# A two-block transformer on one core: nine instead of six pairs of feed-forward tiles by seven half products, with h parked in DRAM meanwhile

## The chip, the core and the metric

The kernel runs on one NeuronCore of a Trainium2 chip. The metric is device microseconds of one execution. TensorE (PE) multiplies; its weight loads are listed apart (PEld). VectorE (DVE) and ScalarE (ACT) do elementwise work, GpSimd (POOL) sets up constants and issues DMAs of its own queue, and SyncE (SP) issues the weight loads. Each engine works through its own list in order and waits on semaphores.

## The reference

512 tokens of width 1024 go through two blocks. The first has two layers of feed-forward, hybrid mixer, feed-forward; the second has one mixer of state-space and linear-recurrent branches and one feed-forward. So there are five feed-forwards, each with 2816 hidden columns (22 tiles of 128):

```python
def _swiglu(x, w_gate, w_up, w_down):
    hid = jax.nn.silu(jnp.einsum('bsd,df->bsf', x, w_gate)) * jnp.einsum('bsd,df->bsf', x, w_up)
    return jnp.einsum('bsf,fd->bsd', hid, w_down)
...
h = h + 0.5 * _swiglu(_rmsnorm(h, ffn1_norm[l]), ffn1_w_gate[l], ffn1_w_up[l], ffn1_w_down[l])
```

All is fp32 in and out.

## The kernel before, in words

**Numbers.** Each fp32 operand is split into a high part and a low part (fp32r). A product is three matmuls (mm3, L928 to L930): high by high, low by high, high by low. A weight tile goes by SP's DMA into one of four raw buffers, ACT writes its high part (L1579), DVE subtracts for the low part (L2226). Splits run three units ahead of the product that uses them; a unit is a raw tile of up to 1024 columns.

**A feed-forward** (`ffn`) computes 22 gate and 22 up products, then 8 down products (add_h_all). A plain product is 8 x 3 matmuls with 512 moving columns (all tokens), into one of two PSUM banks; in the first feed-forward two more banks are lent. DVE takes the result (gate: L2494, up: L2501), ACT applies Silu, ACT and DVE write the hidden tile's high and low parts (L1767, L2504). The normed rows live in `hn` (8 blocks of 128 features, high and low, 512 tokens each), the residual in `h` (8 blocks), the hidden tiles in slots 0 to 43.

**Seven half products.** For a pair of tiles listed in SEVEN, one matrix (gate or up) is done as a two by two block product with seven multiplications instead of eight: the blocks are the pair's two tiles by two halves of the 1024 features, and the tokens are halved. A group of seven (`seven_products`) runs in the order A1, E3, B2, A12, C1, B22, C4, each of 4 x 3 matmuls with 256 moving columns. Four of the seven use sums of token halves (`turned(1)` for E3, `turned(2)` for B2, `turned(0)` for C1, `turned(3)` for B22); the others use quarters of hn: rows 0 to 3 by tokens 0 to 255, rows 4 to 7 by both halves. DVE adds the weights' quarters (sums_of, L2232 to L2237), which takes three and a half splits a group rather than two. In `after`, DVE takes the results: A12 (L2249 gate, L2252 up), c22 and c21 (L2256, L2262), c2 (L2266, L2269) and, after C4, c1 (L2274, L2276).

**Where the sums come from.** Beside the first two pairs, which are plain, nine steps (`halves_step`) make differences of halves of h and turn them into the four operands: d, x, t3, t2, t4 on DVE, high parts on ACT (L1625, L1630), low parts on DVE (L2316, L2329). They are let in by `beside`: each half of a tile (one call for two of its eight blocks) adds the pace to a running amount, and each whole unit of it lets one step in; the fraction is carried into the mixers. The four operands lie in slots 28 to 43, which are the hidden tiles of pairs 7 to 10, so pairs after 7 are plain; the scratch (F_D, F_X, F_3, F_2, F_4) lies in slots 12 to 21. Before, SEVEN has pairs 2 to 7, pair 4 with its gate alone.

**The end of a feed-forward.** TensorE's `banks_back` (L1013) waits for c1 of the last group, then the down products follow (22 x 3 matmuls of 512 columns each, three weight units each). After each down product DVE multiplies and adds to h (L2474, L2477), and `new_tile` writes hn of the next stage.

**POOL's program** (`pool_program`) issues constants and, within the mixers, zeroes tiles and moves blocks and rows through DRAM; all of it is in one order, with waits on marks of the mixer.

Of the kernel before, what the change touches and what calls it, by code (L numbers as in the profile page):

```python
# [8 lines left out]
F = mybir.dt.float32  # L9
R = mybir.dt.float32r  # L10
ACT = mybir.ActivationFunctionType
ALU = mybir.AluOpType

T = 512
# [64 lines left out]
F_T, F_D, F_X, F_3, F_2, F_4, F_PACE = (28, 32, 36, 40), 12, 14, 16, 18, 20, 0.6  # L79
# [3 lines left out]
SEVEN = {p: (up,) for p, up in ((2, True), (3, True), (4, False), (5, True), (6, True), (7, True))}  # L83
# [49 lines left out]
class Kernel:  # L133


    def __init__(self, nc, ins, out, ctx):
# [40 lines left out]
        self.ft_v, self.ft_a = steps("ft_v", "d x t3 t2 l1 t4 l3 l2 l4"), steps("ft_a", "h1 h3 h2 h4")  # L177
# [68 lines left out]
        self.h = [place(f"h{i}", T) for i in range(8)]  # L246
# [46 lines left out]
    def turned(self, n):  # L293
        return self.slot(F_T[n], 2, R), self.slot(F_T[n] + 2, 2, R)
# [52 lines left out]
class Program:  # L347
# [219 lines left out]
    def seven_products(self, f, i, hid):  # L567
        self.begin_product(None)
        a = self.free[0]
        for n in range(7):  # L570
            self.half_product(n, a)
            self.between(n, a, i, hid)
            if n == A1:
                self.end_pair()
            if n in (E3, A12, B22, C4):
                if n == A12:
                    self.made()
                self.u += 1
                self.split_ahead(n)
# [343 lines left out]
class Tensor(Program):  # L923
# [92 lines left out]
    def half_product(self, n, a):  # L1016
# [23 lines left out]
        for j in range(4):  # L1040
# [3 lines left out]
            else:  # L1044
                hi, lo = k.turned(moving)
                s = slice(256 * j, 256 * j + 256)
# [503 lines left out]
class Scalar(Program):  # L1550
# [67 lines left out]
    def halves_step(self, f, n):  # L1618
# [8 lines left out]
        elif n in (3, 5, 6):  # L1627
            name, at, x, scale = {3: ("3", 1, F_3, 1.0), 5: ("2", 2, F_2, -1.0), 6: ("4", 3, F_4, -1.0)}[n]
            self.wait_ge(*k.ft_v.at(f, "t" + name))
            e.activation(k.turned(at)[0][:, :], k.slot(x, 2)[:, :], ACT.Copy, scale=scale).then_inc(*k.ft_a.up(f, "h" + name))  # L1630

# [560 lines left out]
class Vector(Program):  # L2192
# [91 lines left out]
    def halves_step(self, f, n):  # L2284
# [27 lines left out]
        elif n == 4:  # L2312
            self.wait_ge(*k.ft_a.at(f, "h1"))
# [5 lines left out]
        elif n == 5:  # L2319
            self.wait_ge(*k.ft_v.at(f, "t2"))  # L2320
            for j in range(4):
                m = e.scalar_tensor_tensor(out=t4[:, at[j]], in0=k.h[j + 4][:, one], scalar=col(j + 4), in1=t2[:, at[j]],
                                           op0=ALU.mult, op1=ALU.subtract)
            m.then_inc(*k.ft_v.up(f, "t4"))
        else:
            name, to, t, scale = (("3", 1, t3, 1.0), ("2", 2, t2, -1.0), ("4", 3, t4, -1.0))[n - 6]
# [3 lines left out]
                                   op0=ALU.mult, op1=ALU.subtract).then_inc(*k.ft_v.up(f, "l" + name))  # L2330

# [136 lines left out]
    def add_h(self, i, scale, f=None):  # L2468
# [3 lines left out]
        if f is not None:  # L2472
            g = k.tmp(0)
# [922 lines left out]
```

## Time and profile before

| | us |
|---|---|
| median of 3 runs | 3229.08 (3227.15 to 3229.86) |
| the profiled execution's own time | 3232.4 |
| its span, first to last instruction | 3230.5 |
| TensorE busy | 3167.1 (98%) |
| VectorE busy | 2025.7 (63%) |
| ScalarE busy | 1457.1 (45%) |

Busy time of TensorE is modelled: matmuls overlap, so one matmul's length in the list is longer than the pace at which they start. Where the pace matters, starts are compared. Times in the rows are microseconds from the span's start. The five feed-forwards' seven-product runs begin at 63, 773, 1125, 1835 and 2907 us.

### The profile page before, as it was taken

The numbers are of one execution on the slowest core, as the hardware profiler recorded it, in microseconds if no ns is written. First come the engines' busy times: TensorE is split into PE (matmuls) and PEld (weight loads), VectorE is DVE, ScalarE is ACT, GpSimd is POOL, SyncE is SP. The second block draws the span as 40 slices with busy tenths as digits, with TensorE's granted clock in tenths as the row PEclk, the third lists the DMA queues.
The fourth block names the chain that finished last, engine by engine and source line by source line (L and its number), as shares of the span: only waits on it lengthen the run. The fifth ranks groups of instructions, "written<-read, shape, count | busy, mean of one in ns | idle before, by whom it ended". The sixth has DMA issues, their size and how long they took to land.

```text
span 3230.5 us, 43458 instructions
## 1 busy us (share of the span) xinstructions
PE 3167.1 (98%) x17020; PEld 2697.5 (83%) x17020; DVE 2025.7 (63%) x3095; ACT 1457.1 (45%) x2145; POOL 71.0 (2%) x137
## 2 busy tenths in 40 slices
PE   9999999999999999999999999999999999999998
PEld 7988876788988899887678898888888888889987
DVE  7853565767843686346575785467766687468633
ACT  5542335454532454233545553346445476345422
POOL 0000000100000000000010000000000000000000
PEclk9999999999999999999999999999999999999999
DMA  4333322122333233332211233332322223323331
GB/s 142 105 110 95 97 82 75 34 69 85 102 113 99 87 98 117 95 97 88 69 46 43 92 105 115 97 104 92 105 92 82 87 91 102 106 85 99 118 91 66
DMA packets 102746, 296.80 MB, mean 92 GB/s; under 512 B 15440, under 2 KB 26464, under 8 KB 102544
## 3 DMA queue, kind: packets, MB, share of 16 engines
q1 hardware_dynamic: 96336, 277.91, 27.2%
q0 software_dynamic: 5344, 14.02, 1.6%
q8 instruction: 137, 2.24, 0.3%
q10 hardware_dynamic: 864, 2.10, 0.2%
q14 instruction: 65, 0.53, 0.1%
HBM read 291.03 MB, written 2.95 MB: 91 GB/s over the span
## 4 chain that ended last, share of the span: by engine, by line
PE 85%; DVE 7%; ACT 5%; issue 2%; DMA 1%; POOL 0%; DVEq 0%; ACTq 0%; POOLq 0%
PE ps L928 26%; PE ps L930 26%; PE ps L929 26%; PE ps L937 2%; ACT wh L1579 1%; DVE wl L2226 1%; DVE mf L2539 1%; ACT L1559 1%; PE ps L942 1%; PE ps L1460 1%; PE ps L1307 1%; PE ps L1340 1%; PE ps L1456 0%; PE ps L1390 0%; ACT mf L2140 0%
## 5 line engine op out<-in xcount | busy, mean ns | idle before, releaser
L1579 ACT ACTIVATE wh<-raw 128x1024 fp32r<-128x1024 f32 (+3 forms) x634 | 621.9, 982 | 1105.6 <-PE ps L930 1063.2
L2226 DVE TENSOR_TENSOR wl<-raw,wh 128x1024 fp32r<-128x1024 f32 (+3 forms) x634 | 716.0, 1129 | 512.2 <-ACT wh L1579 508.8
L928 PE MATMUL ps<-hnh,wh 128*128 128x512 f32 (+1 forms) x2492 | 918.8, 369 | 6.9 <-DVE hnl L2345 3.3
L929 PE MATMUL ps<-hnl,wh 128*128 128x512 f32 (+1 forms) x2492 | 904.5, 363 | 0.0
L930 PE MATMUL ps<-hnh,wl 128*128 128x512 f32 (+1 forms) x2492 | 904.3, 363 | 0.0
L928 PE MATMUL ps<-mr,wh 128*128 128x512 f32 (+1 forms) x2180 | 758.4, 348 | 0.9 <-DVE mr L2844 0.5
L930 PE MATMUL ps<-mr,wl 128*128 128x512 f32 (+1 forms) x2180 | 755.3, 346 | 0.0
L929 PE MATMUL ps<-mr,wh 128*128 128x512 f32 (+1 forms) x2180 | 754.9, 346 | 0.0
L928 PEld LDWEIGHTS ps<-hnh,wh 128*128 128x128 f32 x2492 | 473.7, 190 | 86.4 <-issue 11.4
L930 PEld LDWEIGHTS ps<-hnh,wl 128*128 128x128 f32 x2492 | 473.2, 190 | 74.0
L929 PEld LDWEIGHTS ps<-hnl,wh 128*128 128x128 f32 x2492 | 473.9, 190 | 71.8 <-issue 2.7
L928 PEld LDWEIGHTS ps<-mr,wh 128*128 128x128 f32 x2180 | 413.1, 189 | 51.9 <-issue 2.5
L930 PEld LDWEIGHTS ps<-mr,wl 128*128 128x128 f32 x2180 | 412.9, 189 | 51.5
L929 PEld LDWEIGHTS ps<-mr,wh 128*128 128x128 f32 x2180 | 413.1, 190 | 49.8
L1559 ACT ACT_TABLE_LOAD x110 | 141.1, 1283 | 2.7 <-PEq L3390 0.7
L2539 DVE SCALAR_TENSOR_TENSOR mf<-mf,col,mf 128x511 f32<-128x511 f32 x174 | 130.1, 747 | 4.4 <-ACT mf L2116 1.4
L2501 DVE TENSOR_TENSOR mf<-mf,ps 128x512 f32<-128x512 f32 x60 | 41.2, 687 | 128.4 <-PE ps L930 128.4
L928 PE MATMUL ps<-wh,hnh 128*128 128x256 f32 (+1 forms) x256 | 88.8, 347 | 1.5 <-DVE wl L2226 1.5
L930 PE MATMUL ps<-wh,hnl 128*128 128x256 f32 (+1 forms) x256 | 86.3, 337 | 0.0
L929 PE MATMUL ps<-wl,hnh 128*128 128x256 f32 (+1 forms) x256 | 86.1, 336 | 0.0
L2474 DVE SCALAR_TENSOR_TENSOR mf<-ps,mf 128x512 f32<-128x512 f32 x40 | 27.7, 692 | 89.7 <-PE ps L930 89.7
L2494 DVE TENSOR_TENSOR mf<-ps,mf 128x512 f32<-128x512 f32 x50 | 34.5, 690 | 72.1 <-PE ps L930 72.0
(343 smaller groups left out, 2826.4 us busy)
## 6 DMA issues: line engine op xcount, KB each, us to landing
raw<-in_w_in SPq DMA_DIRECT2D x140, 512.0 KB, 3.4
raw<-in_ffn_w_gate SPq DMA_DIRECT2D x87, 512.0 KB, 3.5
raw<-in_ffn_w_up SPq DMA_DIRECT2D x87, 512.0 KB, 4.2
raw<-in_ffn_w_down SPq DMA_DIRECT2D x64, 512.0 KB, 3.5
raw<-in_w_ffn_in SPq DMA_DIRECT2D x44, 512.0 KB, 3.5
raw<-in_ffn_w_down SPq DMA_DIRECT2D x32, 384.0 KB, 3.1
raw<-in_w_out SPq DMA_DIRECT2D x32, 256.0 KB, 2.7
mf<-cs_rows POOLq DMA_DIRECT2D x32, 256.0 KB, 3.8
```

The source lines that it names most:

```text
L928: self.e.matmul(out, ah, bh, start=start, stop=False, skip_group_check=shared)
L929: self.e.matmul(out, ah, bl, start=False, stop=False, skip_group_check=shared)
L930: m = self.e.matmul(out, al, bh, start=False, stop=stop, skip_group_check=shared)
L937: m = self.e.matmul(out[:, 128 * c:128 * c + 128], a, b, start=True, stop=True)
L942: m = self.e.transpose(out[:, n * j:n * j + n], x, ident)
L1307: m = self.e.matmul(k.ps[bank][:, at:at + w], k.slot(kk + p)[pr, 128 * jt:128 * jt + 128], k.slot(q + p)[pr, 128 * jt:T], start=True, stop ...
L1559: self.e.preload_act_table_set(self.held)
L1579: self.e.activation(k.spl[k.spl_of[u]][0][:, 0:n], x[:, 0:n], ACT.Copy).then_inc(k.w_hi, 1)
L2226: self.e.tensor_tensor(lo[:, 0:n], x[:, 0:n], hi[:, 0:n].bitcast(F), ALU.subtract).then_inc(k.w_lo, 1)
L2494: self.e.tensor_tensor(k.tmp(i % 2)[:, :], k.ps[self.made_in[-back]][:, :], k.rs[:, :], ALU.mult).then_inc(k.took, 1)
L2501: e.tensor_tensor(g[:, :], g[:, :], self.bank()[:, :], ALU.mult).then_inc(k.took, 1)
L2539: self.e.scalar_tensor_tensor(out=s[:, d:T], in0=x[:, 0:T - d], scalar=w(n), in1=s[:, d:T], op0=ALU.mult, op1=ALU.add).then_inc(*V.up(c, f ...
```

## The change

SEVEN now lists pairs 2 to 10, gate and up both. The operands move: sums 1 and 2 (`turned(1)`, `turned(2)`) into the place of h, sum 3 (`moving(3, j)`) into the second token half of hn's blocks 0 to 3, which no half product reads; sum 0 stays in slots, now 40 to 43. h goes to DRAM and comes back (`swap_h`, issued by POOL): out once d is made, back once the last group's c1 is written. ACT's high parts of sums 1 and 2 wait for the copy out, DVE's residual additions for the copy back. t4 is made before the low part of sum 0; sum 3's high and low parts are written in the first group, behind A1; the pace is 0.7. The diff:

```diff
@@ -76,11 +76,11 @@
 S_W, S_S, S_LO, S_DD, S_EC, S_SQ = (33, 34, 35, 8), 36, 37, 41, 43, 44
 L_Y, L_U, L_YL, L_UH, L_R, L_I = (17, 21, 25, 37, 13), (29, 31), (33, 35), 9, 41, 43
 OUT_T, H_ROWS, LAST_H = 100, 44, 44
-F_T, F_D, F_X, F_3, F_2, F_4, F_PACE = (28, 32, 36, 40), 12, 14, 16, 18, 20, 0.6
+F_1, F_D, F_X, F_3, F_2, F_4, F_PACE = 40, 12, 14, 16, 18, 20, 0.7
 F_GAIN = (("ffn1_norm", 0), ("ffn2_norm", 0), ("ffn1_norm", 8), ("ffn2_norm", 8), ("norm2_w_2", 0))
 
 
-SEVEN = {p: (up,) for p, up in ((2, True), (3, True), (4, False), (5, True), (6, True), (7, True))}
+SEVEN = {p: (True,) for p in range(2, 11)}
 PLAIN, OF_3, OF_24, OF_1 = range(4)
 A1, E3, B2, A12, C1, B22, C4 = range(7)
 L_GATE, L_HI, L_LO = (35, 36), (9, 10, 11, 12, 41, 42, 43, 44), (29, 30, 31, 32, 33, 34, 35, 36)
@@ -174,7 +174,7 @@
         self.ffn_s, self.ffn_a, self.ffn_v, self.ffn_h = (steps(n, x) for n, x in (("ffn_s", "silu"), ("ffn_a", "hi"), ("ffn_v", "lo"), ("ffn_h", "rs")))
         self.add_v, self.se_p = steps("add_v", "s3 s1 s2 s4"), steps("se_p", "a1 b2 c1")
         self.se_a, self.se_v = steps("se_a", "b c e s"), steps("se_v", "c22 c21 c2 c1")
-        self.ft_v, self.ft_a = steps("ft_v", "d x t3 t2 l1 t4 l3 l2 l4"), steps("ft_a", "h1 h3 h2 h4")
+        self.ft_v, self.ft_a = steps("ft_v", "d x t3 t2 t4 l1 l3 l2 l4"), steps("ft_a", "h1 h3 h2 h4")
 
         self.sp_a, self.sp_v = steps("sp_a", "abs exp ln inv"), steps("sp_v", "u m ratio rest out")
         self.zeroed, self.row_a, self.row_v = sem("zeroed"), sem("row_hi"), sem("row_lo")
@@ -243,7 +243,12 @@
             self.at += -(-width * 4 // 64) * 64
             return t
 
-        self.h = [place(f"h{i}", T) for i in range(8)]
+        self.h_base = self.at
+        self.h_all = place("h", 8 * T)
+        self.h = [self.h_all[:, T * i:T * i + T] for i in range(8)]
+        self.h_sums = [nc.alloc_sbuf_tensor_at(f"hs{i}", [128, 1024], R, offset=self.h_base + 4096 * i) for i in range(4)]
+        self.h_save = nc.dram_tensor("h_save", (128, 8 * T), F).ap()
+        self.h_out, self.h_back = sem("h_out"), sem("h_back")
         self.hn_base = self.at
         self.hn = [(place(f"hnh{i}", T, R), place(f"hnl{i}", T, R)) for i in range(8)]
         self.raw = [place(f"raw{i}", 1024) for i in range(NRAW)]
@@ -291,7 +296,13 @@
         return self.raw[r % NRAW], self.raw_in[r % NRAW], 16 * (r // NRAW + 1)
 
     def turned(self, n):
-        return self.slot(F_T[n], 2, R), self.slot(F_T[n] + 2, 2, R)
+        return (self.slot(F_1, 2, R), self.slot(F_1 + 2, 2, R)) if n == 0 else self.h_sums[2 * n - 2:2 * n]
+
+    def moving(self, n, j):
+
+        if n == 3:
+            return [x[:, 256:512] for x in self.hn[j]]
+        return [x[:, 256 * j:256 * j + 256] for x in self.turned(n)]
 
     def part(self, i, h):
 
@@ -572,6 +583,8 @@
             self.between(n, a, i, hid)
             if n == A1:
                 self.end_pair()
+                if i == 2 * min(SEVEN) and not hid:
+                    self.halves_step(f, 9)
             if n in (E3, A12, B22, C4):
                 if n == A12:
                     self.made()
@@ -1042,8 +1055,8 @@
                 hi, lo = k.hn[j if n == A1 else j + 4]
                 s = slice(256, 512) if n == C4 else slice(0, 256)
             else:
-                hi, lo = k.turned(moving)
-                s = slice(256 * j, 256 * j + 256)
+                hi, lo = k.moving(moving, j)
+                s = slice(0, 256)
             up = None
             if j == 3:
                 up = k.se_p.up(w, {A1: "a1", B2: "b2", C1: "c1"}[n])[0] if n in (A1, B2, C1) else k.unit_done
@@ -1624,10 +1637,16 @@
                 s = slice(256 * j, 256 * j + 256)
                 m = e.activation(k.turned(0)[0][:, s], k.slot(F_D, 2)[:, s], ACT.Copy, scale=k.cl(gain, g + j))
             m.then_inc(*k.ft_a.up(f, "h1"))
-        elif n in (3, 5, 6):
-            name, at, x, scale = {3: ("3", 1, F_3, 1.0), 5: ("2", 2, F_2, -1.0), 6: ("4", 3, F_4, -1.0)}[n]
-            self.wait_ge(*k.ft_v.at(f, "t" + name))
+        elif n in (6, 7):
+            name, at, x, scale = (("3", 1, F_3, 1.0), ("2", 2, F_2, -1.0))[n - 6]
+            self.wait_ge(*k.ft_v.at(f, "t4"))
+            self.wait_ge(k.h_out, 16 * (f + 1))
             e.activation(k.turned(at)[0][:, :], k.slot(x, 2)[:, :], ACT.Copy, scale=scale).then_inc(*k.ft_a.up(f, "h" + name))
+        elif n == 9:
+            self.wait_ge(k.unit_done, self.u)
+            for j in range(4):
+                m = e.activation(k.moving(3, j)[0], k.slot(F_4, 2)[:, 256 * j:256 * j + 256], ACT.Copy, scale=-1.0)
+            m.then_inc(*k.ft_a.up(f, "h4"))
 
     def ffn_silu(self, f, i):
         k = self.k
@@ -2310,24 +2329,31 @@
                                            op0=ALU.mult, op1=ALU.add)
             m.then_inc(*k.ft_v.up(f, "t2"))
         elif n == 4:
+            self.wait_ge(*k.ft_v.at(f, "t2"))
+            for j in range(4):
+                m = e.scalar_tensor_tensor(out=t4[:, at[j]], in0=k.h[j + 4][:, one], scalar=col(j + 4), in1=t2[:, at[j]],
+                                           op0=ALU.mult, op1=ALU.subtract)
+            m.then_inc(*k.ft_v.up(f, "t4"))
+        elif n == 5:
             self.wait_ge(*k.ft_a.at(f, "h1"))
             hi, lo = k.turned(0)
             for j in range(4):
                 m = e.scalar_tensor_tensor(out=lo[:, at[j]], in0=d[:, at[j]], scalar=col(j), in1=hi[:, at[j]].bitcast(F),
                                            op0=ALU.mult, op1=ALU.subtract)
             m.then_inc(*k.ft_v.up(f, "l1"))
-        elif n == 5:
-            self.wait_ge(*k.ft_v.at(f, "t2"))
-            for j in range(4):
-                m = e.scalar_tensor_tensor(out=t4[:, at[j]], in0=k.h[j + 4][:, one], scalar=col(j + 4), in1=t2[:, at[j]],
-                                           op0=ALU.mult, op1=ALU.subtract)
-            m.then_inc(*k.ft_v.up(f, "t4"))
-        else:
-            name, to, t, scale = (("3", 1, t3, 1.0), ("2", 2, t2, -1.0), ("4", 3, t4, -1.0))[n - 6]
+        elif n in (7, 8):
+            name, to, t, scale = (("3", 1, t3, 1.0), ("2", 2, t2, -1.0))[n - 7]
             hi, lo = k.turned(to)
             self.wait_ge(*k.ft_a.at(f, "h" + name))
             e.scalar_tensor_tensor(out=lo[:, :], in0=t[:, :], scalar=scale, in1=hi[:, :].bitcast(F),
                                    op0=ALU.mult, op1=ALU.subtract).then_inc(*k.ft_v.up(f, "l" + name))
+        elif n == 9:
+            self.wait_ge(*k.ft_a.at(f, "h4"))
+            for j in range(4):
+                hi, lo = k.moving(3, j)
+                m = e.scalar_tensor_tensor(out=lo, in0=t4[:, at[j]], scalar=-1.0, in1=hi.bitcast(F),
+                                           op0=ALU.mult, op1=ALU.subtract)
+            m.then_inc(*k.ft_v.up(f, "l4"))
 
     def multiply_tokens(self, banks, half, j):
         pass
@@ -2471,6 +2497,7 @@
         b = k.ps[self.made_in[-1]]
         if f is not None:
             g = k.tmp(0)
+            self.wait_ge(k.h_back, 16 * (f + 1))
             self.e.scalar_tensor_tensor(out=g[:, :], in0=b[:, :], scalar=scale, in1=k.rs[:, :],
                                         op0=ALU.mult, op1=ALU.mult).then_inc(*k.ffn_h.up(8 * f + i, "rs"))
             self.wait_ge(*k.ffn_h.at(8 * f + i, "rs"))
@@ -3123,6 +3150,15 @@
     e.wait_ge(k.stored, 64)
 
 
+def swap_h(k, e, f):
+
+    e.wait_ge(*k.ft_v.at(f, "d"))
+    e.dma_start(k.h_save, k.h_all[:, :]).then_inc(k.h_out, 16)
+    e.wait_ge(*k.se_v.at(2 * len(SEVEN) * (f + 1) - 1, "c1"))
+    e.wait_ge(k.h_out, 16 * (f + 1))
+    e.dma_start(k.h_all[:, :], k.h_save).then_inc(k.h_back, 16)
+
+
 def pool_program(k, e):
 
     e.dma_start(k.cst[:, 0:NEARLY], k.I["consts"][:, 0:NEARLY]).then_inc(k.loaded["ident"], 16)
@@ -3149,6 +3185,7 @@
         at = COLS[name][0]
         e.dma_start(k.gate_bias[32 * s:32 * s + 4, :], k.I["cols"][0:4, at:at + 2]).then_inc(k.loaded["gate"], 16)
     for l in range(2):
+        swap_h(k, e, 2 * l)
         e.wait_ge(k.unit_done, k.marks["small"][l])
         e.memset(k.slot(M_EM, dt=R)[:, :].bitcast(F), 0.0).then_inc(k.zeroed, 1)
         e.memset(k.slot(M_NG, dt=R)[:, :].bitcast(F), 0.0).then_inc(k.zeroed, 1)
@@ -3186,6 +3223,7 @@
                         k.slot(D_BLK, 2)[:, 256 + 256 * s:512 + 256 * s]).then_inc(k.blk_back[s], 16)
         e.wait_ge(k.blk_zero, 2 * (l + 1))
         k.set_blocks(e, l, 1, D_X, k.blk_x)
+        swap_h(k, e, 2 * l + 1)
     e.wait_ge(*k.sr_v.at(0, "cs"))
     for g in range(4):
         e.dma_start(k.cs_rows[g].rearrange("c j i -> j c i"),
@@ -3197,6 +3235,7 @@
                 e.wait_ge(*k.g_p.at(g - (n < 4), f"v{(n + 4) % 8}"))
             rows = k.cs_rows[g, n // 2, 4 * (n % 2):4 * (n % 2) + 4, :].rearrange("j i -> (j i)")
             e.dma_start(k.slot(S_W[n % 4])[:, :], rows.partition_broadcast(128)).then_inc(k.w_in[n % 4], 16)
+    swap_h(k, e, 4)
 
 
 def plan_units(ins):
```

## Rows read from the trace of the kernel before

**Rows 1.** The page: busy time by engine, the granted clock in 40 slices.
```profile
PE 3167.1 (98%) x17020; PEld 2697.5 (83%) x17020; DVE 2025.7 (63%) x3095; ACT 1457.1 (45%) x2145; POOL 71.0 (2%) x137
...
PEclk9999999999999999999999999999999999999999
```

**Rows 2.** The page: the chain that ended last, by engine and by line.
```profile
PE 85%; DVE 7%; ACT 5%; issue 2%; DMA 1%; POOL 0%; DVEq 0%; ACTq 0%; POOLq 0%
PE ps L928 26%; PE ps L930 26%; PE ps L929 26%; PE ps L937 2%; ACT wh L1579 1%; DVE wl L2226 1%; DVE mf L2539 1%; ACT L1559 1%; PE ps L942 1%; PE ps L1460 1%; PE ps L1307 1%; PE ps L1340 1%; PE ps L1456 0%; PE ps L1390 0%; ACT mf L2140 0%
```

**Rows 3.** Timeline of PE, third feed-forward: start, length (us), what.
```profile
1186.59 0.28 PE L928 MATMUL ps<-hnh,wh 128*128 128x256 f32 x1
...
1247.07 0.40 PE L928 MATMUL ps<-hnh,wh 128*128 128x512 f32 x1
...
1312.37 0.39 PE L928 MATMUL ps<-mr,wh 128*128 128x512 f32 x1
```

**Rows 4.** Those two stretches: length, PE busy (instructions), granted clock, DMA share, GB/s.
```profile
1186.60:1247.10 60.50, 60.50 (x506) 1.00 0.34 107
1247.10:1312.40 65.30, 65.30 (x291) 1.00 0.34 107
```

**Rows 5.** Stretches of an up and a gate group: PE, PEld, DVE, ACT, POOL busy.
```profile
1206.70:1216.80 10.10, 10.10 (x86) 10.10 (x85) 9.94 (x16) 6.13 (x11) 0.00 (x0) 1.00 0.34 105
1216.80:1226.90 10.10, 10.10 (x86) 10.10 (x85) 8.82 (x14) 6.13 (x11) 0.00 (x0) 1.00 0.32 105
```

**Rows 6.** Timeline of DVE at the end of six groups.
```profile
1247.05 1.23 DVE L2226 TENSOR_TENSOR wl<-raw,wh 128x1024 fp32r<-128x1024 f32 x1
1248.19 0.41 DVE L2276 TENSOR_TENSOR mf<-mf,ps 128x256 f32<-128x256 f32 x1
```

**Rows 7.** Timelines, second feed-forward: the first group; two steps of the sums.
```profile
740.12 1.71 ACT L1625 ACTIVATE mr<-mf,col 128x256 fp32r<-128x256 f32 x4 [1.84 <-DVE mf L2294]
...
747.92 1.67 DVE L2316 SCALAR_TENSOR_TENSOR mr<-mf,col,mr 128x256 fp32r<-128x256 f32 x4
...
772.65 0.28 PE L928 MATMUL ps<-hnh,wh 128*128 128x256 f32 x1
...
774.29 0.37 ACT L1595 ACTIVATE ps<-ps 128x256 f32<-128x256 f32 x1 [0.33 <-PE ps L930]
...
778.61 0.42 DVE L2249 TENSOR_TENSOR mf<-ps,mf 128x256 f32<-128x256 f32 x1 [0.44 <-PE ps L930]
```

**Rows 8.** Timeline of DVE, second feed-forward: d and x.
```profile
738.66 1.43 DVE L2294 TENSOR_TENSOR mf<-h 128x256 f32<-128x256 f32 x4
740.00 1.14 DVE L2298 TENSOR_SCALAR mf<-h,col 128x256 f32<-128x256 f32 x4
```

**Rows 9.** Timeline of PE, second feed-forward: the second pair's gate product starts.
```profile
750.24 0.50 PE L928 MATMUL ps<-hnh,wh 128*128 128x512 f32 x1 [0.44 <-DVE mf L2494]
750.58 0.40 PE L929 MATMUL ps<-hnl,wh 128*128 128x512 f32 x1
```

**Rows 10.** DMA issues of POOL's queue; then the span's last 8.5 us by stretch.
```profile
mf<-in_ret POOLq DMA_DIRECT2D x8, 256.0 KB, 4.0
...
mf<-in_rope POOLq DMA_DIRECT2D x2, 576.0 KB, 4.0
...
3222.00:3230.50 8.50, 0.00 (x0) 0.00 (x0) 2.49 (x7) 2.19 (x3) 0.00 (x0) 0.58 0.62 247
```

**Rows 11.** Timeline of DVE, second feed-forward: the first residual addition.
```profile
974.89 0.69 DVE L2474 SCALAR_TENSOR_TENSOR mf<-ps,mf 128x512 f32<-128x512 f32 x1 [2.12 <-PE ps L930]
...
976.23 1.22 DVE L2226 TENSOR_TENSOR wl<-raw,wh 128x1024 fp32r<-128x1024 f32 x1
```

**Rows 12.** A wait in a dense stretch; granted clock around it and in a mixer.
```profile
2641.33 0.47 PE L928 MATMUL ps<-hnh,wh 128*128 128x512 f32 x1 [1.55 <-DVE wl L2226]
...
2636.00:2646.00 10.00, 8.45 (x38) 1.00 0.37 124
468.00:476.00 8.00, 6.32 (x21) 0.79 0.21 68
```

## The prediction

> **What bounds the kernel now.** I read the page first, then the chain, then the feed-forward stretches at close range. TensorE is busy 98% of the span at full granted clock [rows 1], and 85% of the chain that ended last is its own work, three quarters of the span on the three lines of the split product alone [rows 2]. So time changes only if TensorE gets fewer or shorter matmuls, or is made to wait. Its matmuls follow each other at a fixed pace. One stretch holds six seven-product groups, then six plain pairs of products: the first 256-column matmul starts at 1186.59, the first 512-column one after them at 1247.07, the first of the down product at 1312.37 [rows 3]. That is 60.48 us for 6 x 84 = 504 matmuls (120 ns each) and 65.30 us for 12 x 24 = 288 (226.7 ns each). The busy counts of the two stretches fit (506 and 291, each with a few of the neighbours), and TensorE has no idle time in either [rows 4]. Hence a group of seven half products costs 60.48/6 = 10.08 us, and the two plain products that it replaces 65.30/6 = 10.88 us.
>
> **The exchange.** A feed-forward has 44 gate and up products. Before: 11 groups and 22 plain products. After: pairs 2 to 10, both matrices, 18 groups and 8 plain products. So 7 more groups in each of 5 feed-forwards, 35 x (10.88 - 10.08) = **-28.1 us**. A quarter of the saving of an eighth in columns is lost because a 256-column matmul takes 120 ns, more than half of 226.7. The weight loads are the nearest reason: PEld is busy all of 10.10 us in a group [rows 5]. The Trainium skill (TensorE: Matmul & The Clock Gate, Back-to-back issue gap) gives 262 and 518 cycles at full clock for 256 and 512 columns, 109 and 216 ns; by that a group would save 1.19 us and the sum would be near 3196 us. The rows here are the same instructions, 55 groups of them, and speak against it: chance 0.01.
>
> **Do the other engines carry it?** A group costs VectorE more (four sums, three and a half splits). It is busy 9.94 us of 10.10 in an up group and 8.82 in a gate group [rows 5], 18.8 of 20.2 a pair: it keeps up, with 1.4 us spare in each pair. Before, pair 4's plain up product gave a rest after 5 groups, and a run was 6 at most; after it is 18. A lag would have to grow for this to matter, and none does over 5 or 6 groups: TensorE has no gap. I put it at 0.
>
> **The end of the run.** After the last C4 TensorE waits (banks_back, L1013) for VectorE's last product, c1. Before, three plain pairs lay between, and the wait cost nothing; that cover is gone. At the end of six groups C4 ends at 1247.07, VectorE is still in a split, and c1 (L2276) runs from 1248.19 to 1248.60 [rows 6]: 1.53 us later. What follows is plain tiles there and down tiles now, with the same splits, so the lag should stay. With 0.1 us to pass the semaphore and 0.1 to get going again (in [rows 9] 0.34 us pass between the first two matmul starts after a wait, against 0.23): 1.7 us, 5 times, **+8.5 us**. Bounds: 0.4 (the instruction alone) to 3 us (two splits ahead of it), +2 to +15. I take the row, as it is the same place.
>
> **The moved sums.** The fourth sum's high and low halves leave the plain stretch for the first group, 4 ACT and 4 VectorE instructions of 256 columns, by like rows 1.71 and 1.67 us [rows 7]. In the second feed-forward the group starts at 772.65; ACT is free at 774.7, so the high halves are done by 776.4, the low ones by 778.1. B22, which needs them, is the sixth of seven half products and starts at 772.65 + 5 x 1.44 = 779.85. VectorE's A12 product slips from 778.61 to about 779.1 [rows 7]; VectorE catches up in its spare time. 0, at most 0.5 us x 5.
>
> **The steps at pace 0.7.** Due steps are pace x half-tile calls, the fraction carried on. In the second feed-forward d, x and t3 now run beside up 0; t2 and t4 beside gate 1; l1 and the first copy beside up 1. Gate 1's product, for which TensorE idles 0.44 us today [rows 9], then has 3.3 us of steps ahead of it rather than 5.0: a gain of at most 0.6 us, perhaps 1.2 in all, which I don't count. The carried fraction also shifts the mixers' side work by under a step: 0.4 becomes 0.8 in the first mixer, 0.2 in the second, and stays 0.2 for the last block. No row prices it; a step is 1 to 2 us on VectorE, so -4 to +4 us, taken as 0.
>
> **h to DRAM.** New: 2 MB out and 2 MB back in each feed-forward, issued by POOL. Out starts after d (740.09 in the second feed-forward, [rows 8]). ACT's high halves of sums 3 and 2 now wait for it; behind them on ACT stand weight splits, and behind them on VectorE the low halves and then the product that frees up 1's bank (L2501). TensorE needs that bank at up 2, 750.24 + 5.44 = 755.7. From landing to a free bank: 1.06 (high half) + 1.22 (low) + 0.68 + 0.2 = 3.2 us, so it must land by 752.5, 12.4 us after d. Price of 2 MB: no row has it whole. The near end is the output, 2 MB by four transfers inside the last 8.5 us [rows 10]; the far end takes eight times a 256 KB load of POOL's queue, 8 x 4.0 = 32 us. But 576 KB on that queue take the same 4.0 us [rows 10], so size weighs little, and I take 8.5 + 0.5 for the issue: landing at 749.1, cost 0. In the first feed-forward four banks are in turn, so the room is larger.
>
> Back: POOL issues it at the last c1; VectorE waits for it before the first residual addition, 66 x 0.2267 = 15.0 us later. Behind that wait stand a bank and the split of the third down tile's first unit (976.23, [rows 11]), needed two products, 29.9 us, after the start. With 2.7 us of additions and split it may land 27 us after c1. Cost 0. POOL itself is held until then, but its next work waits for the mixer anyway. SP's weight loads use the same 16 DMA engines; four raw buffers, and a DMA share of a third [rows 5], leave room.
>
> **The sum.** -28.1 + 8.5 = -19.6 us. Against the profiled execution (3232.4 us, span 3230.5 and 1.9 around it) 3212.8; the median of the runs shown, 3229.08, is 3.3 lower: **3209.5 us**.
>
> **Rivals.**
> *Slower: POOL's copies are slow.* No transfer of POOL's queue shown here is larger than 576 KB [rows 10], and both copies are asked for while VectorE is busy. At the far price, 32 us, out lands 20 us late in four feed-forwards and back 5.5 late in five: 80 + 27 - 19.6 = +87, 3316 us. It decides from about 17 us for 2 MB: 5 us late x 4 eats the gain. Against it stand the 4.0 us of 576 KB. The Trainium skill (SBUF — State Buffer, the box on DVE blocking DMA under "two separate sides") says that POOL cannot write descriptors while VectorE runs a two-port operation, which one-input fp32 operations can be. Here that could only be x (TENSOR_SCALAR, right behind d, 1.1 us, [rows 8]), an estimated 1.1 us; no run here shows it. Chance 0.06.
> *Out somewhat late*, 13 to 17 us beside weight loads: up to 5 x 4, 3212 to 3229. Chance 0.1.
> *The clock falls after the idle time at the end.* It did where TensorE worked in bits (0.79 granted in 468 to 476), but a wait of 1.55 us in a dense stretch left it at 1.00 [rows 12], at 2.4 GHz. If it fell for 3.4 us each time at half speed: 5 x 1.7 = 8.5, 3218. Chance 0.08.
> *The change does only its arithmetic*, the end's wait being covered: 3201. Chance 0.04.
>
> **The numbers.** Forecast 3209.5, chance 0.71. Its own bounds (mixers 4 either way, entry 2.5, end wait -6.5 to +6.5, seldom all together) give 3202 to 3217; with the clock and part of the late case 3202 to 3220. 0.2% is 6.5 us, about what a measurement of this kernel can tell from no change. Faster by more (under 3222.6): forecast, clock, bare arithmetic and half of the late case, 0.88; same 0.06; slower 0.06.
>
> **What would show it.** 90 groups of 84 matmuls at 120 ns; 18 of them in a row without a gap; a wait of L928 for L2274/L2276 near 1.5 us five times; the copies landing under 12 us; no wait of TensorE for L2501 or L2474. Wrong if 256-column matmuls slow down on h's place, if gaps appear inside the run, or if ACT sits long on the copy out.

## The result, and the profile after

The changed kernel takes 3197.23 us (median of 4 runs, 3196.08 to 3197.51); the kernel before, beside it, 3228.80 (4 runs, 3227.15 to 3229.86). The ratio is 0.9901, 95% interval 0.9889 to 0.9913: 31.6 us saved, where 19.6 were forecast and the range ended at 3202. The profiled execution took 3197.38, its span is 3195.6.

The page after, busy time by engine, the granted clock in 40 slices, and the DMA issues of POOL's queue (median us to landing last); it answers to [rows 1] and [rows 10]:

```profile
PE 3133.7 (98%) x18280; PEld 2730.9 (85%) x18280; DVE 2197.0 (69%) x3425; ACT 1560.8 (49%) x2370; POOL 77.0 (2%) x147
...
PEclk9999999999999999999999999999999999999999
...
h_save<-h POOLq DMA_DIRECT2D x5, 2048.0 KB, 7.6
h<-h_save POOLq DMA_DIRECT2D x5, 2048.0 KB, 9.9
```

TensorE is still the bound, with 1260 more and shorter matmuls and 33 us less busy time; VectorE went from 63 to 69%. Windows of the changed kernel, second feed-forward (start and end, length; busy time and instructions of PE, PEld, DVE, ACT and POOL; granted clock; DMA share; GB/s): the run of 18 groups of seven, then the gap between its last matmul and the down product:

```profile
756.79:938.23 181.44, 181.44 (x1514) 181.39 (x1512) 166.56 (x251) 110.87 (x183) 0.00 (x0) 1.00 0.34 105
...
938.23:939.39 1.16, 0.16 (x2) 0.00 (x0) 1.11 (x2) 0.91 (x1) 0.00 (x0) 1.00 0.67 239
```

The run has 1512 matmuls (two of the 1514 counted are its neighbours) in 181.44 us, 120.0 ns each and 10.08 us a group, without an idle moment and at full granted clock. To see where the rest went, both traces are cut at the same places, and the stretches (worked out from matmul starts in the two timelines) are set side by side. Some 0.5 us at the entry of each run, the same in both, stands in no row:

| stretch, us | before | after | times | sum of the differences |
|---|---|---|---|---|
| start to the first run | 62.7 | 61.3 | 1 | -1.3 |
| run of seven-product groups (before: with pair 4's plain up product) | 121.77 | 181.44 | 5 | +298.3 |
| last C4 to the down product | 65.31 | 1.16 to 1.26 | 5 | -320.6 |
| down product (66 x 8 matmuls; the last one only to the part shown) | 119.68 | 119.83 | 5 | +0.7 |
| down to next run, with mixer 1 | 402.2 | 392.0 | 1 | -10.2 |
| down to next run, no mixer between (second to third feed-forward) | 45.40 | 46.63 | 1 | +1.2 |
| down to next run, with mixer 2 | 402.9 | 400.1 | 1 | -2.8 |
| down to next run, with the last block's mixer | 764.5 | 764.3 | 1 | -0.3 |

Together -35.0, the difference of the spans (3230.5 and 3195.6). The profiled execution before (3232.4) lies 3.6 over the median here, hence 31.6 between the medians. Each feed-forward changes by 59.66 - 64.14 + 0.15 = -4.33 us, so the exchange with its end wait is -21.7, near the -19.6 of the forecast. The other 13.4 are almost all in the three stretches with a mixer (-13.3), whose code the change doesn't touch; by the medians, some 10 are left for them.

### The profile page after: what moved, and what is told of

Same layout as the page of the kernel before. It is cut to its first block, busy times and chain, and to the rows that moved or that the text cites. A ratio compares the mean times of both kernels' runs of the same rounds, so it can differ in the third digit from the quotient of the medians.

```text
span 3195.6 us, 46644 instructions
## 1 busy us (share of the span) xinstructions
PE 3133.7 (98%) x18280; PEld 2730.9 (85%) x18280; DVE 2197.0 (69%) x3425; ACT 1560.8 (49%) x2370; POOL 77.0 (2%) x147
## 4 chain that ended last, share of the span: by engine, by line
PE 85%; DVE 8%; ACT 5%; issue 2%; DMA 0%; POOL 0%; DVEq 0%; ACTq 0%
PE ps L941 26%; PE ps L943 25%; PE ps L942 25%; DVE wl L2245 2%; PE ps L950 2%; ACT wh L1592 1%; DVE mf L2566 1%; PE ps L955 1%; ACT L1572 1%; PE ps L1473 1%; PE ps L1320 1%; PE ps L1353 1%; PE ps L1469 0%; ACT mf L2159 0%; PE ps L1403 0%
## 5 line engine op out<-in xcount | busy, mean ns | idle before, releaser
L941 PE MATMUL ps<-hnh,wh 128*128 128x256 f32 (+1 forms) x2712 | 918.9, 339 | 8.5 <-DVE mf L2521 2.4
L943 PE MATMUL ps<-hnh,wl 128*128 128x256 f32 (+1 forms) x2712 | 905.8, 334 | 0.0
L942 PE MATMUL ps<-hnl,wh 128*128 128x256 f32 (+1 forms) x2712 | 905.6, 334 | 0.0
L941 PE MATMUL ps<-mr,wh 128*128 128x512 f32 (+1 forms) x1660 | 611.8, 369 | 6.3 <-DVE mf L2295 5.1
L943 PE MATMUL ps<-mr,wl 128*128 128x512 f32 (+1 forms) x1660 | 608.2, 366 | 0.0
L942 PE MATMUL ps<-mr,wh 128*128 128x512 f32 (+1 forms) x1660 | 607.8, 366 | 0.0
L941 PEld LDWEIGHTS ps<-mr,wh 128*128 128x128 f32 x1660 | 313.3, 189 | 58.3 <-DVE mf L2295 6.1
L942 PEld LDWEIGHTS ps<-mr,wh 128*128 128x128 f32 x1660 | 313.3, 189 | 49.6
L941 PE MATMUL ps<-hs,wh 128*128 128x256 f32 x720 | 203.8, 283 | 0.0
L942 PE MATMUL ps<-hs,wh 128*128 128x256 f32 x720 | 203.8, 283 | 0.0
L943 PE MATMUL ps<-hs,wl 128*128 128x256 f32 x720 | 203.8, 283 | 0.0
L941 PEld LDWEIGHTS ps<-hs,wh 128*128 128x128 f32 x720 | 138.2, 192 | 0.0
L942 PEld LDWEIGHTS ps<-hs,wh 128*128 128x128 f32 x720 | 138.2, 192 | 0.0
L943 PEld LDWEIGHTS ps<-hs,wl 128*128 128x128 f32 x720 | 138.2, 192 | 0.0
```

The source lines that it names most:

```text
L941: self.e.matmul(out, ah, bh, start=start, stop=False, skip_group_check=shared)
L942: self.e.matmul(out, ah, bl, start=False, stop=False, skip_group_check=shared)
L943: m = self.e.matmul(out, al, bh, start=False, stop=stop, skip_group_check=shared)
```

## The experiments

### The pace, in either kernel

What the change alters for a mixer is the fraction of a step with which it begins, since `beside` carries it on: with pace 0.6 the three mixers begin with 0.4, 0.4 and 0.2, with 0.7 with 0.8, 0.2 and 0.2. The first run puts the old pace into the changed kernel, the second the new pace into the kernel before. Each run below had the kernel before measured beside it (medians 3228.7 to 3229.6), so runs taken at different times can be compared.

```diff
-F_1, F_D, F_X, F_3, F_2, F_4, F_PACE = 40, 12, 14, 16, 18, 20, 0.7
+F_1, F_D, F_X, F_3, F_2, F_4, F_PACE = 40, 12, 14, 16, 18, 20, 0.6
```

> The changed kernel with the old pace of 0.6, nothing else. Theory 1 (the unforeseen 13 us are the fraction of a step that the feed-forward's pace carries into the mixers: 0.8 and 0.2 now, 0.4 and 0.4 with pace 0.6): the first mixer's stretch takes 402 us again, the second's 403, the whole about 3210. Theory 2 (they come from the rest of the change: the copies, the new places, the order of steps): both stretches stay at 392 and 400, the whole at 3197.

Measured 3203.86 (3203.23 to 3205.87; 0.9919 of before, 0.9904 to 0.9934): 6.6 more than the changed kernel, half of what the first theory expected (3210). The stretch of mixer 1 is back at 399.9, and the one between the second and third feed-forward, which holds only the prologue (the two plain pairs with the nine steps), at 45.40. Mixer 2 stays at 400.1, so fractions of 0.4 and 0.2 are alike there; the 402 and 403 that were expected are the stretches of the kernel before, and why those are longer is taken up under what stays open.

```diff
-F_T, F_D, F_X, F_3, F_2, F_4, F_PACE = (28, 32, 36, 40), 12, 14, 16, 18, 20, 0.6
+F_T, F_D, F_X, F_3, F_2, F_4, F_PACE = (28, 32, 36, 40), 12, 14, 16, 18, 20, 0.7
```

> The kernel before with the pace 0.7, nothing else: the mixers begin with the fractions 0.8 and 0.2 as in the changed kernel. Theory 1 (carried fraction): 3229 - 13 = 3216, with the mixers' stretches at 392 and 400. Theory 2 (rest of the change): 3229, stretches at 402 and 403.

Measured 3217.55 (3215.47 to 3220.12; 0.9958, 0.9942 to 0.9975): one digit makes the kernel before 12.0 us shorter than it is beside it (3229.55), with no exchange, no copy and no moved sum. Mixer 1 falls to 392.3.

What is gained there can be read off. Windows of mixer 1's stretch, first of the kernel before, then of the changed one, then of the changed one with pace 0.6:

```profile
369.99:772.17 402.18, 382.57 (x1991) 309.00 (x1990) 262.25 (x455) 190.96 (x305) 23.03 (x40) 0.98 0.22 69
```

```profile
364.34:756.32 391.98, 377.99 (x1992) 306.58 (x1990) 260.67 (x454) 190.00 (x304) 23.63 (x41) 0.99 0.24 76
```

```profile
364.61:764.47 399.86, 379.85 (x1992) 307.66 (x1990) 260.94 (x454) 190.02 (x304) 23.66 (x41) 0.99 0.24 75
```

The same matmuls (1991 and 1992 recorded): from the first to the second, 5.6 us less idle time (402.18 - 382.57 = 19.6 against 14.0) and 4.6 less busy time, which is time at half clock (0.98 and 0.99 granted). One place shows both. Kernel before, timelines of DVE and of PE, then windows, one around them and one from the wait's end on:

```profile
530.73 1.23 DVE L2226 TENSOR_TENSOR wl<-raw,wh 128x1024 fp32r<-128x1024 f32 x1 [2.92 <-ACT wh L1579]
531.88 2.32 DVE L2539 SCALAR_TENSOR_TENSOR mf<-mf,col,mf 128x511 f32<-128x511 f32 x3
534.11 0.75 DVE L2782 TENSOR_TENSOR mf<-ps,mf 128x256 f32<-128x256 f32 x2
...
535.00 4.53 PE L1390 MATMUL ps<-mf,mf 128*64 128x512 f32 x16 [3.84 <-DVE mf L2782]
```

```profile
529.00:537.00 8.00, 4.16 (x16) 2.31 (x16) 4.71 (x7) 4.13 (x6) 0.00 (x0) 0.79 0.21 68
...
535.00:540.50 5.50, 5.50 (x19) 2.72 (x20) 0.52 (x1) 0.60 (x1) 0.00 (x0) 0.50 0.01 3
```

The same work in the changed kernel, in the same two views:

```profile
515.31 1.02 DVE L2809 TENSOR_TENSOR mf<-ps,mf 128x384 f32<-128x384 f32 x2
...
517.95 0.75 DVE L2809 TENSOR_TENSOR mf<-ps,mf 128x256 f32<-128x256 f32 x2
...
521.41 2.37 PE L1403 MATMUL ps<-mf,mf 128*64 128x512 f32 x16
```

```profile
518.00:526.00 8.00, 8.00 (x42) 5.52 (x41) 4.91 (x9) 6.17 (x8) 0.00 (x0) 1.00 0.16 38
```

Before, the step that weighs the last scores (L2782) falls behind a weight split, which itself waits for ACT, and three convolution taps. TensorE stands for 3.84 us and then works at 0.50 granted (1.2 GHz): the 16 matmuls of the product take 4.53 us. With 0.8 carried in, the last weighing (L2809 now) comes 10.5 us earlier, counted from the stretch's start (517.95 - 364.34 = 153.6 against 164.1), ahead of that queue: its product (L1403) waits for nothing, the clock stays at 1.00 (2.4 GHz), and the 16 matmuls take 2.37 us. A second wait for L2782, 1.68 us at 470.60 in the kernel before, is gone too; the two make up 5.5 of the 5.6 us. The longer wait is in the traces of all runs at this same product: 3.8 or 3.9 us in every mixer begun with 0.2 or 0.4, 4.2 with 0.05, 5.2 with 0.6, and none in any mixer begun with 0.8, in either kernel.

### The fraction alone

If that is the cause, the fraction can be set by hand. The next run also moves TensorE's wait at the end of the run of groups (a run in the next section does that alone); the others set a value at the start of the two mixers of the first block (`mixer`), in the changed kernel or in the kernel before. What the last block then begins with is carried from there.

```diff
         self.pace = PACE_ROWS
+        self.due = 0.8
```

> The changed kernel with the end wait moved as in e3_end_wait_later, and the fraction of a step set to 0.8 where each mixer begins. The first mixer has 0.8 in the changed kernel by itself (392 us), the second 0.2 (400 us). If the fraction decides, the second mixer's stretch falls to about 392 too, and the whole to 3191 - 8 = 3183. If the second mixer differs for another reason, it stays at 400, and the whole at 3191.

Measured 3179.87 (3179.34 to 3181.82; 0.9848, 0.9831 to 0.9864), 11.4 less than the run without that line (3191.25, below): mixer 2 from 399.5 to 392.2, the last block, to which 0.8 is carried too, from 765.3 to 760.4; this second part had not been expected.

The same line with 0.6, and with 0.05, in the changed kernel:

> The changed kernel with the fraction 0.6 at both mixers' beginning. If the gain comes when side steps fall early enough, 0.6 is between 0.4 (400 us) and 0.8 (392): a stretch at one of the two values, both mixers alike; the whole 3189 (both at 392) or 3205 (both at 400). If the fraction is not what decides, 392 and 400 as before, 3197.

Measured 3213.67 in a single run, outside both values expected: the mixers are near 400 (399.6 and 401.9), but the last block, to which 0.6 is carried, rises to 771.5.

> The changed kernel with the fraction 0.05 at both mixers' beginning: by the fraction's theory both stretches at 400 or worse, the whole at 3205 or more; by the other 3197.

Measured 3211.46 in a single run, as expected. And with 0.8 in the two mixers of the kernel before, whose pace of 0.6 it keeps:

> The kernel before, with its own pace of 0.6, and the fraction set to 0.8 where each mixer begins: nothing of the exchange in it. If the fraction decides, both mixers' stretches fall from 402 and 403 to about 392, the whole from 3229 to about 3209. If the pace itself or the exchange is needed, it stays at 3229.

Measured 3216.28 (3213.91 to 3221.27; 0.9961, 0.9946 to 0.9976): both mixers fall by 9 to 10, but the last block rises to 773.1, because 0.8 in mixer 2 leaves 0.6 to it at this pace. This rise was not expected, and the whole is 7 over the 3209 that was. The two mixers' windows of this run:

```profile
369.22:761.66 392.44, 379.61 (x1991) 308.23 (x1990) 262.09 (x455) 191.39 (x305) 23.02 (x40) 0.99 0.22 71
1421.54:1815.24 393.70, 378.22 (x1992) 306.76 (x1990) 261.81 (x455) 191.38 (x305) 23.02 (x40) 0.99 0.22 71
```

The next run set the pace of the best version back to 0.6:

> The version with the end's wait behind the first down product and the fraction of a step set to 0.8 at each mixer's start, now with the prologue's pace back at 0.6. Theory (the pace costs the mixers only through the fraction it leaves behind, and itself only the prologue): mixers as at 0.7 (392 and 392), the last block as there (760), the stretch between two feed-forwards back from 46.6 to 45.4; total 3177 to 3181, like the 3179.9 of pace 0.7. Rival (a slower pace delays the sums and so the mixers, whatever the fraction): both mixers near 400 again, 3190 or above.

Measured 3188.34 (3186.77 to 3191.08; 0.9871, 0.9855 to 0.9888). The mixers came as the theory has it (391.8 and 394.7), the last block did not: 770.9, 0.6 again, and the whole is 7 over the range expected. The last two runs therefore set 0.8 at the last block's start too (one more line, at `self.pace = PACE_SSM_ROWS`), one in that version, one in the kernel before:

> Pace 0.6, the fraction set to 0.8 at the start of all three mixers (in the run before this the last one still began with 0.6: 0.4 left by the second mixer and 32 calls at 0.6), the end's wait behind the first down product. Theory (the fraction alone decides): the last block falls from 770.9 to the 760.4 of the other run with 0.8, in total 3188.3 - 10.5 = 3178, within 2. Rival (at pace 0.6 the last block is slow for another reason): it stays at 771 and 3188.

Measured 3179.50 (3178.97 to 3180.64; 0.9847, 0.9832 to 0.9861): the last block is at 761.3, and the rival falls. The last block's windows of these two runs, with 0.6 and with 0.8:

```profile
2100.11:2871.02 770.91, 758.62 (x3580) 625.39 (x3579) 518.14 (x838) 405.51 (x572) 20.09 (x37) 1.00 0.31 96
```

```profile
2097.64:2858.93 761.29, 754.81 (x3579) 622.81 (x3578) 518.09 (x838) 404.81 (x571) 20.08 (x37) 1.00 0.31 98
```

> The kernel before, with the fraction set to 0.8 at the start of all three mixers and nothing else. Theory: mixers 392 to 394 as in the run with two of them set, last block 760.4 for 773: 3216.3 - 12.7 = 3203.6, within 3. Against the run beside it, which has pace 0.6 and the same fractions, the exchange of nine for six pairs then stands alone, without the end's wait: 35 x 0.8 = 28.1 us, less up to 1 for the start. If the difference is under 26 or over 30, the exchange is worth something else than its matmuls.

Measured 3208.46 (3205.08 to 3208.93; 0.9932, 0.9916 to 0.9949), 5 over the expectation, though its stretches are as expected (393.3, 392.7, 761.2). The expectation was worked out amiss: it took a stretch of the profiled execution (3221.27) off the median (3216.28); off the profiled execution itself, 12.7 less gives 3208.6. So 20 us of the kernel before lie in one number. Against the run beside it the exchange stands alone: 3208.46 - 3179.50 = 29.0 by the medians, and 5 x (181.43 - 121.77 - 65.31) = -28.25 by the stretches, where 28.1 was forecast.

All these runs together; in brackets the idle time of TensorE in the stretch (length less PE busy, from windows like those above):

| run | fractions | mixer 1 | mixer 2 | last block |
|---|---|---|---|---|
| before | 0.4, 0.4, 0.2 | 402.2 (19.6) | 402.9 (20.9) | 764.5 (8.3) |
| changed | 0.8, 0.2, 0.2 | 392.0 (14.0) | 400.1 (19.2) | 764.3 (9.1) |
| changed, pace 0.6 | 0.4, 0.4, 0.2 | 399.9 (20.0) | 400.1 (20.6) | 763.3 (8.6) |
| before, pace 0.7 | 0.8, 0.2, 0.2 | 392.3 (12.9) | 400.3 (19.6) | 764.6 (9.3) |
| changed, 0.05 | 0.05 in all | 399.7 (20.1) | 405.2 (21.3) | 766.0 (9.6) |
| changed, 0.6 | 0.6 in all | 399.6 (19.3) | 401.9 (19.9) | 771.5 (12.7) |
| before, 0.8 in two | 0.8, 0.8, 0.6 | 392.4 (12.8) | 393.7 (15.5) | 773.1 (13.2) |
| 0.8, pace 0.6 | 0.8, 0.8, 0.6 | 391.8 (13.6) | 394.7 (14.6) | 770.9 (12.3) |
| 0.8 (pace 0.7) | 0.8 in all | 392.5 (13.5) | 392.2 (14.5) | 760.4 (4.6) |
| 0.8, pace 0.6, in all | 0.8 in all | 392.6 (13.4) | 392.4 (14.6) | 761.3 (6.5) |
| before, 0.8 in all | 0.8 in all | 393.3 (12.8) | 392.7 (15.1) | 761.2 (6.4) |

The idle time follows the fraction, whichever kernel it is in. For the mixers it has two levels, 12.8 to 15.5 us at 0.8 and 19.2 to 21.3 at all else (18.6 once, in the run of the next section); in the last block 0.6 is the worst. The busy time varies beside it as time at half clock comes and goes, 377.6 to 380.4 in a mixer at 0.8 and 378.6 to 383.9 at all else. These ranges overlap, and each is read from one profiled execution of a kernel, so the idle time is the firm part of the gain and the share at half clock is not.

### The wait at the end of the run

Timeline of the changed kernel at the end of the second feed-forward's run, DVE and then PE; it answers to [rows 6]:

```profile
937.45 0.69 DVE L2288 TENSOR_TENSOR mf<-mf,mf 128x512 f32<-128x512 f32 x1
938.06 0.95 DVE L2245 TENSOR_TENSOR wl<-raw,wh 128x768 fp32r<-128x768 f32 x1
938.93 0.41 DVE L2295 TENSOR_TENSOR mf<-mf,ps 128x256 f32<-128x256 f32 x1
...
938.11 0.28 PE L943 MATMUL ps<-hnh,wl 128*128 128x256 f32 x1
939.39 0.50 PE L941 MATMUL ps<-mr,wh 128*128 128x512 f32 x1 [1.01 <-DVE mf L2295]
939.73 0.40 PE L942 MATMUL ps<-mr,wh 128*128 128x512 f32 x1
```

The wait is where it was forecast, but 1.16 us long (1.26 once) and 0.15 more in the down product, not 1.7: the split ahead of c1 is now the third unit of a down tile, 768 columns in 0.95 us where [rows 6] show 1024 in 1.23. The next run moves the wait behind the first down product, which needs none of the banks that c1 reads:

```diff
-        self.wait_ge(*self.k.se_v.at(self.w - 1, "c1"))
+        self.back = self.k.se_v.at(self.w - 1, "c1")
...
     def add_h(self, i, scale, f=None):
+        if self.back is not None:
+            self.wait_ge(*self.back)
+            self.back = None
```

> The changed kernel, with TensorE's wait for the last c1 moved behind the first down product, whose bank it does not touch. If the wait at the run's end costs what the trace shows (1.17 us from C4's end to the down product, against 0 for an unbroken row, and 0.15 to get going), 5 x 1.2 to 1.3 = 6 us less: 3191. Rival: another wait takes its place there (the down weights' low parts, the last hidden tiles), and the time stays within 1 us of 3197.

Measured 3191.25 (3190.74 to 3192.01; 0.9879, 0.9864 to 0.9894), 6.0 less, as expected. Its PE timeline at that place:

```profile
937.45 0.28 PE L945 MATMUL ps<-hnh,wl 128*128 128x256 f32 x1
937.57 0.40 PE L943 MATMUL ps<-mr,wh 128*128 128x512 f32 x1
```

The down product follows the last C4 at the usual 0.12 us, and takes 119.71.

### The copies of h

The prediction gave the copy out until 12.4 us after d, and the copy back until 27 us after the last c1. Both were in time: TensorE waits for neither. To see whether these bounds are real, each copy was doubled, the copy out first.

```diff
     e.dma_start(k.h_save, k.h_all[:, :]).then_inc(k.h_out, 16)
+    e.dma_start(k.h_twice, k.h_all[:, :]).then_inc(k.h_out, 16)
...
-    e.wait_ge(k.h_out, 16 * (f + 1))
+    e.wait_ge(k.h_out, 32 * (f + 1))
```

> The changed kernel with the copy of h out asked for twice (the second into another tensor in DRAM), and everything that waited for the copy waiting for both. In the changed kernel the copy landed 7.2 to 8.6 us after its issue, and the prediction gave it until 12.4 us after d. If two transfers share the DMA engines and take 12 to 16 us together, they land 1 to 4 us past that point in the four feed-forwards with two banks: with the deadline right, TensorE waits for a gate or up result beside pairs 0 and 1 and the run takes 3200 to 3212. If the deadline was drawn too early (the rival), nothing changes: 3197 within 2, and TensorE has no new wait in the stretch before the first group of seven.

Measured 3208.73 (3208.63 to 3209.03; 0.9939, 0.9923 to 0.9956), 11.5 more than the changed kernel. From its timelines of POOL, ACT and PE in the second feed-forward (d ends there at 726.03), its DMA view of 720 to 745 us in 40 slices, and its waits of PE (in all, times, longest), one fence each:

```profile
726.32 0.61 POOL L3157 DMA_DIRECT2D h_save<-h  x1 [116.00 <-DVE mf L2314]
726.93 0.56 POOL L3158 DMA_DIRECT2D h_twice<-h  x1
...
740.50 2.00 ACT L1645 ACTIVATE hs<-mf 128x1024 fp32r<-128x1024 f32 x2 [4.81 <-DMA h_twice<-h]
...
743.47 0.50 PE L942 MATMUL ps<-hnh,wh 128*128 128x512 f32 x1 [2.29 <-DVE mf L2529]
```

```profile
GB/s 0 0 0 0 0 0 0 0 0 131 203 406 413 419 419 419 419 419 419 419 446 419 393 367 439 301 393 505 374 203 288 315 393 262 20 26 20 0 0 0
```

```profile
PE ps L942 <- DVE mf L2529: 8.3, 4, 3.0
```

The second copy lets ACT go at 740.4, 14.4 us after d and 2.0 past the bound, and TensorE waits 2.29 us for the up product's bank, by the chain that was foretold (high half, low half, product), four times; the four stretches grow by 1.8 to 3.3 us, 11.2 in all. So the bound lay at some 12.1. Two transfers of 2 MB and the weights between them move 419 GB/s in most of the busy slices (a packet counts in the slice in which it starts, so single slices show up to 505), which is near the 435 that the Trainium skill (DMA: Bandwidth & Descriptors, Where 436 GB/s comes from) gives as the ceiling of the fabric.

```diff
     e.dma_start(k.h_all[:, :], k.h_save).then_inc(k.h_back, 16)
+    e.dma_start(k.h_all[:, :], k.h_save).then_inc(k.h_back, 16)
+    e.wait_ge(k.h_back, 32 * f + 16)
...
-            self.wait_ge(k.h_back, 16 * (f + 1))
+            self.wait_ge(k.h_back, 32 * (f + 1))
```

(the added wait stands between the two copies.)

> The changed kernel with h copied back twice, one transfer after the other, and the residual additions waiting for the second. One took 9.9 us (median), so both should land 19 to 23 us after the last c1; the prediction let the copy land 27 us after it. If that is right the time stays at 3197 within 2 although the first residual addition now waits some 4 to 8 us for the copy. If the first addition's delay reaches TensorE at once (the rival), 5 feed-forwards lose 4 us or more each: 3217 or above.

Measured 3196.60 (3196.45 to 3199.28; 0.9904, 0.9889 to 0.9919): nothing lost. Its DVE timeline after the second feed-forward's run, and its waits of DVE:

```profile
938.88 0.41 DVE L2295 TENSOR_TENSOR mf<-mf,ps 128x256 f32<-128x256 f32 x1
...
958.73 0.69 DVE L2501 SCALAR_TENSOR_TENSOR mf<-ps,mf 128x512 f32<-128x512 f32 x1 [6.16 <-DMA h<-h_save]
```

```profile
DVE mf L2501 <- DMA h<-h_save: 30.1, 5, 6.7
```

The first residual addition now stands 6 us for the copy and starts 19.4 us after c1's end, and no TensorE wait follows. The bound of 27 us itself was not reached by any run.

## Why the prediction was wrong, and where it was right

**The step that failed** is the last of "The steps at pace 0.7": the carried fraction that "becomes 0.8 in the first mixer" was bounded at -4 to +4 us with "No row prices it; a step is 1 to 2 us on VectorE", and "taken as 0". It was worth 8 to 10 us in the first mixer (7.9 between the two paces in the changed kernel, 9.9 in the kernel before). The other two fractions that it lists moved little: with 0.4 and 0.2 the second mixer of the changed kernel stands idle for 20.6 and 19.2 us and takes the same 400.1, and the last block kept its 0.2. The reasoning was wrong in kind: a step let in earlier doesn't move the end by its own 1 to 2 us; it moves a whole queue of splits and taps from before to behind a result for which TensorE stands: two waits, 3.84 and 1.68 us in the kernel before, and half clock after them. The trace of before had rows that priced the place, the 3.84 us wait for L2782 and the 4.53 us of the product after it; they were not brought together with a fraction that the prediction itself had worked out.

**The prologue, the same paragraph.** The gain of "at most 0.6 us, perhaps 1.2 in all" came out as a loss of 1.2 in the third feed-forward. There the changed kernel puts three steps ahead of gate 1's product where the one before has two:

```profile
1078.34 1.66 DVE L2328 SCALAR_TENSOR_TENSOR mf<-h,col,mf 128x256 f32<-128x256 f32 x4
1080.03 1.67 DVE L2334 SCALAR_TENSOR_TENSOR mf<-h,col,mf 128x256 f32<-128x256 f32 x4
1081.63 1.66 DVE L2341 SCALAR_TENSOR_TENSOR mr<-mf,col,mr 128x256 fp32r<-128x256 f32 x4
1083.21 0.68 DVE L2521 TENSOR_TENSOR mf<-ps,mf 128x512 f32<-128x512 f32 x1
...
1083.95 0.50 PE L941 MATMUL ps<-hnh,wh 128*128 128x512 f32 x1 [0.92 <-DVE mf L2521]
```

(timelines of DVE and PE, changed kernel). In the second feed-forward, the only one worked out, it is the other way round, as foretold: the wait of [rows 9] is gone. The fraction differs between the two, so one of five places stood for all. It is the pace and not the exchange: the kernel before has 46.5 there at 0.7, the changed one 45.4 at 0.6.

**The end of the run** was mis-sized, not misplaced: +8.5 forecast, 5 x (1.19 + 0.15) = +6.7 measured, because "the same splits" held 768 columns instead of 1024. The clock did not fall there: 1.00 in the window of the gap, and in the 8 us from the gap's start on:

```profile
938.23:946.23 8.00, 6.99 (x32) 5.66 (x31) 3.54 (x5) 3.08 (x4) 0.56 (x1) 1.00 0.89 341
```

**The exchange** was right to 0.2 us: 35 x 0.8 = 28.1 against 28.25 in the stretches of the pair of runs with equal fractions. 1512 matmuls of 256 columns with a weight load each take 120.0 ns, also where the moving operand lies in h's place. The Trainium skill (TensorE: Matmul & The Clock Gate, Back-to-back issue gap) gives 262 cycles, 109 ns at full clock, for 256 columns, but for a matmul by itself; it says there that in a stream with weight loads both operations set the pace. The stream here, slower than 109 ns, fits that.

**Right too:** VectorE keeps up over 18 groups (166.56 of 181.44 us busy, and TensorE has no gap). The moved sums cost TensorE nothing. In the second feed-forward, whose run starts at 756.79, the timelines of ACT and DVE have them at

```profile
758.71 1.33 ACT L1648 ACTIVATE hnh<-mf 128x256 fp32r<-128x256 f32 x4
...
760.07 1.43 DVE L2354 SCALAR_TENSOR_TENSOR hnl<-mf,hnh 128x256 fp32r<-128x256 f32 x4 [0.63 <-ACT hnh L1648]
```

done at 761.50, 2.5 us before B22 (756.79 + 5 x 1.44 = 763.99), and shorter than the like rows taken for them (1.33 and 1.43 for 1.71 and 1.67, [rows 7]). The copies land in 7.6 and 9.9 us (8.5 had been taken). The bound drawn for the copy out was right to 0.3 us, the one for the copy back held as far as it was tried, to 19.4 us; so the rivals of slow and of somewhat late copies are out. What the Trainium skill (SBUF — State Buffer, the box under SBUF: two separate sides) says of POOL's descriptors being held up by VectorE was weighed against x: POOL issued the copy out in 0.61 us beside x and the copy back in 0.54 to 0.56 without it, so no hold-up of the estimated 1.1 us shows here. None of the rivals came about; the miss lies in a part that was given none.

**What stays open.** With equal fractions (0.4, 0.4, 0.2) the mixers of the kernel before take 2 to 3 us more each than those of the changed kernel at pace 0.6, with equal idle time (19.6 and 20.9 against 20.0 and 20.6): more of their time is at half clock. One place of it can be seen. The first wait for the weighing of scores, 1.68 us, is in both, with TensorE busy for 6.32 of the 8 us around it, at 0.79 granted in the kernel before ([rows 12], 468 to 476) and at 1.00 in the changed kernel at pace 0.6:

```profile
463.00:471.00 8.00, 6.32 (x28) 4.35 (x27) 6.14 (x12) 3.72 (x6) 0.00 (x0) 1.00 0.22 69
```

Why the clock falls after a wait in one run and not after the same wait in another was not tried. A part of the 2 to 3 us may be chance: the stretch of mixer 2 begun with 0.2 took 397.8, 399.5 and 400.1 in three versions with the same mixer code. Nor was it followed further why 0.6 is the worst value in the last block.

## What to carry to other kernels

A counter that lets side work in is state that runs through the whole program: when a change alters its pace or its number of calls, work out the value with which every later stage begins, and look in the trace for the waits which that moves, before calling it nothing. Such a phase is worth sweeping by itself (here one number is 20 us of 3229, two thirds of what the whole change brought); and a change should be compared at equal phase, or the phase's gain will be put down to the change. A wait between two products is worth moving behind the next product where that one doesn't need what is waited for; here that gave 6 us.

## What the runs showed of the hardware that had not been expected

- Idle time in a sparse stretch can cost twice: 3.84 us of waiting was followed by 5.5 us at 0.50 granted, in which 16 matmuls took 4.53 us instead of 2.37. It need not: the same wait of 1.68 us came with 0.79 granted over 8 us in one run and with 1.00 in another. In the dense run (PE busy before and after) a gap of 1.16 us left it at 1.00.
- 2 MB on POOL's queue take 7.2 to 8.0 us from SBUF to DRAM, although VectorE is busy for 83 to 99% of that time (7.13 of 7.20 us in the second feed-forward), and 9.2 to 11.4 us back, while VectorE is busy for 32 to 40%: no slowing by a busy VectorE shows. In proportion to 576 KB in 4.0 us [rows 10] both are short. Two copies out side by side land in 7.2 and 13.5 us (medians of five), and slow the loads of gate weights beside them from 4.3 to 7.6 us; no engine waited for those loads.
